# Stick-breaking attention: later blocks' column sums in four column groups, added into the softplus' last row

## The chip, the cores and the metric

The kernel runs on one core of a Trainium2 chip. The metric is the device time of one execution in microseconds (us). Five engines work side by side, each with a queue of its own: TensorE (PE; its weight loads are listed apart as PEld), VectorE (DVE), ScalarE (ACT), GpSimd (POOL) and SyncE (SP), which issues most of the DMAs. They meet only at semaphores.

## What is computed

The reference runs a two-layer block (stick-breaking attention beside differential attention, a hierarchical mixture of experts, a gated per-layer embedding) and then a hybrid mixer between two SwiGLU layers. 512 tokens, model width 1024, everything in float32. The change touches stick-breaking attention alone: 8 heads of width 64 in each of the two layers.

```python
for each block of 128 queries:
    z = einsum('bhqd,bhkd->bhqk', qb, k) * scale
    strict = key_idx[None, :] < q_idx[:, None]
    log_stay = where(strict, log_sigmoid(-z), 0.0)          # = -softplus(z)
    between = cumsum(log_stay, axis=3, reverse=True) - log_stay
    w = where(strict, exp(log_sigmoid(z) + between), 0.0)
    out = einsum('bhqk,bhkd->bhqd', w, v)
```

With sp = softplus(z) on the allowed keys, the logarithm of a weight at key m is z[m] minus the sum of sp over all keys i >= m. That is a triangular sum inside the key block of m and a plain column sum over each later key block.

## The kernel before

**Layout.** Logits stand transposed, keys on the 128 partitions, queries along the free dimension. A head has ten blocks of 128 keys by 128 queries on or under the diagonal, 1280 columns: columns 0 to 511 hold the four diagonal blocks, 512 to 895 the three blocks whose queries lie one block later, 896 to 1023 the one that lies three later, 1024 to 1279 the two that lie two later. Heads go in pairs, `2j` and `2j+1`, and a pair's logits fill six PSUM banks, three for each head.

**One pair.** `logits(j)` (L795) multiplies keys and queries of both heads. ScalarE's `soft` makes log(1 + exp(-|z|)) of each head in three passes over 1280 columns (Abs L2764, Exp L2766, Ln L2768). VectorE's `softplus` (L1717) adds max(z, 0) and writes sp to SBUF. GpSimd zeroes the forbidden half of the four diagonal blocks (L3095). VectorE's `suffix` (L1728, L1731) adds up the later key blocks of the queries that have more than one, into `rd`. TensorE's `log_weights` then adds to the logits in PSUM, in two steps of three matmuls each:

```python
for a, b in ((0, 512), (512, 1024), (1024, 1280)):
    pe.matmul(PSF[:, z + a:z + b], NTRI, sp[:, a:b], ...)
for a, b, src in ((512, 896, sp[:, P:512]), (896, 1024, rd[:, 256:384]), (1024, 1280, rd[:, 0:256])):
    mm = pe.matmul(PSF[:, z + a:z + b], NONES, src, ...)
```

`NTRI` (L807) is minus the triangular matrix; `NONES` (L809), all minus ones, takes the column sums of the later blocks from every row. A float32 matmul shows as two matmul instructions and two weight loads in the trace, so a head has twelve of each here. ScalarE's `weights` (L2776) takes the exponential, GpSimd masks it, and `values(j)` (L820) multiplies with the values.

**What sets the order.** Each engine's program is written out by hand. TensorE's goes round once per pair: `log_weights(2j)`, `log_weights(2j+1)`, a quarter of a gate projection (L634), `logits(j+1)`, the other three quarters, `values(j)`. So the projection is what stands between the logits of a pair and its use. The logits of the next pair need both heads' weights out of PSUM. VectorE's round is `softplus(2j)`, one gate tile (`take_gate`, L1659), `suffix(2j)`, `softplus(2j+1)`, the previous pair's result (`take_heads`, L1737), `suffix(2j+1)`. In the first pair the gate tile stands behind `suffix(0)`, and there is no `take_heads`. Each VectorE instruction waits for the one ahead of it.

Of the kernel before, what the change touches and what calls it, by code (L numbers as in the profile page):

```python
# [16 lines left out]
ALU = mybir.AluOpType  # L17
# [3 lines left out]
P = 128  # L21
# [9 lines left out]
SB_H, DA_H, HD = 8, 4, 64  # L31
# [120 lines left out]
KR_ROPES = MIX_ROPES + 5  # L152
LATENT_BANKS = (4, 6, 7)
# [25 lines left out]
def shape_constants():  # L179
# [4 lines left out]
    before = (i[:, None] < i[None, :]).astype(np.float32)  # L184

    mats = np.concatenate([ident, ones, -ones, ntri, before], axis=1)
# [40 lines left out]
def build_program(nc, A, out):  # L227
    with ExitStack() as ctx:
        def sb(name, shape, dt=F32):
# [21 lines left out]
        IDENT, ONES, NONES, NTRI, BEFORE = (MATS[:, i * P:(i + 1) * P] for i in range(5))  # L251
# [35 lines left out]
                 "pl_landed gain_landed x_low x_high x_landed pos_landed pos2_landed lam_exp rows_zeroed widx_ready tab_ready quads_ready quad_rows x_blocks warm_ready z_store part_done edge_sq edge_tile xsq_ready xsq_used res_scaled res_sum x_0 x_1 w_0 w_1 w_2 gates_scaled roped rep_landed kr_rows kr_full").split()  # L287
# [186 lines left out]
        def _(pe):  # L474
# [298 lines left out]
            def stick_breaking():  # L773
# [643 lines left out]
        def _(v):  # L1417
# [286 lines left out]
            def stick_breaking():  # L1704
# [3 lines left out]
                def softplus(h):  # L1708
                    z = (2 + 3 * (h % 2)) * 512
                    if h % 2 == 0:  # L1710
                        v.wait_ge(Q["z_ready"], now.next("z_ready"))
# [4 lines left out]
                    v.wait_ge(*now.prev())  # L1716
                    v.scalar_tensor_tensor(out=sp, in0=PSF[:, z:z + 1280], scalar=0.0, in1=SOFT[h % 2],  # L1717
                                           op0=ALU.max, op1=ALU.add)\
                        .then_inc(Q["sp_ready"], now.inc("sp_ready"))

                def suffix(h):
# [6 lines left out]
                    v.tensor_tensor(rd[:, 0:256], sp[:, 640:896], sp[:, 256:512], ALU.add)\  # L1728
                        .then_inc(Q["dve_step"], now.inc("dve_step"))
                    v.wait_ge(*now.prev())  # L1730
                    v.tensor_tensor(rd[:, 256:384], sp[:, 1152:1280], rd[:, 128:256], ALU.add)\  # L1731
# [827 lines left out]
        def _(act):  # L2559
# [188 lines left out]
            def stick_breaking():  # L2748
# [6 lines left out]
                def soft(h):  # L2755

                    z = (2 + 3 * (h % 2)) * 512
                    if h % 2 == 0:
                        act.wait_ge(Q["z_ready"], now.next("z_ready"))
                    if h >= 2:  # L2760
                        act.wait_ge(Q["sp_ready"], now.next("sp_ready"))
                    t = SOFT[h % 2]
                    act.wait_ge(*now.prev())
# [323 lines left out]
        def _(pool):  # L3087
# [11 lines left out]
            def softplus(h):  # L3099
                pool.wait_ge(Q["sp_ready"], now.next("sp_ready"))  # L3100
# [324 lines left out]
```

## Time and profile before

| What | Value |
|---|---|
| median of 3 runs | 2976.97 us (2975.96 to 2978.3) |
| the profiled execution | 2975.24 us, of which the span 2973.5 us |
| mean granted TensorE clock of the span | 0.999 of full speed |
| busy in the span | PE 2909.3 us (98%), DVE 1363.2 (46%), ACT 600.5 (20%), POOL 912.3 (31%) |
| stick-breaking on TensorE | from the first logits to the first scores of differential attention: 186.41 to 270.48 us in layer 0, 1019.70 to 1103.77 us in layer 1 |
| one pair of heads on TensorE | 18.95 us (215.32 to 234.26) |

The profile is one execution. Starts are us from the start of the span; a row's second number is the time from the start of its first instruction to the end of its last. A matmul's end lies somewhat behind the start of the next one, as they are pipelined: the pace of a stream is read from start to start. The other engines run one instruction at a time.

### The profile page before, as it was taken

Reading aid. Unit: us, or ns where it says so; the run is one execution under the profiler, and the core shown is the slowest. Engines: PE = TensorE matmul, PEld = TensorE weight load, DVE = VectorE, ACT = ScalarE, POOL = GpSimd, SP = SyncE. Lnnn points to the kernel's source line nnn. Section 1 sums busy time; section 2 is a strip of 40 time slices with the busy share of each in tenths; the row PEclk is TensorE's granted clock in tenths of the full one; section 3 lists DMA queues with packets and bytes.
Section 4 is the critical chain, followed back from the end, with each engine's and each line's share of the span. In section 5 each row is a group of like instructions: output and inputs, shape, how many; then the busy total and the mean of one; then the engine's idle time right before and its main releaser. Section 6 shows DMA issues by size and latency. Waiting matters only on the chain.

```text
span 2973.5 us, 31527 instructions
## 1 busy us (share of the span) xinstructions
PE 2909.3 (98%) x12298; PEld 1855.3 (62%) x12298; DVE 1363.2 (46%) x2249; ACT 600.5 (20%) x1034; POOL 912.3 (31%) x732
## 2 busy tenths in 40 slices
PE   9999999999999999999999999999999999999998
PEld 7865464333468754643333588888764445888887
DVE  6733543333436435432444554442674464644442
ACT  2035322000210263220001400001313351300000
POOL 5500022554124110215551154443310102344442
PEclk9999999999999999999999999999999999999999
DMA  5211125999622201249998222222321211222220
GB/s 192 86 71 43 43 92 197 389 389 394 244 71 87 84 29 57 71 155 372 378 375 332 81 89 85 85 86 86 112 77 57 71 43 57 86 85 85 85 99 29
DMA packets 84229, 412.78 MB, mean 139 GB/s; under 512 B 27620, under 2 KB 30096, under 8 KB 37616
## 3 DMA queue, kind: packets, MB, share of 16 engines
q1 hardware_dynamic: 57664, 387.57, 34.3%
q0 software_dynamic: 26416, 23.19, 2.4%
q8 instruction: 98, 1.61, 0.2%
q14 instruction: 51, 0.42, 0.0%
HBM read 513.38 MB, written 31.46 MB: 183 GB/s over the span
## 4 chain that ended last, share of the span: by engine, by line
PE 91%; DMA 4%; DVE 3%; issue 1%; ACT 1%; SPq 0%; POOL 0%; DVEq 0%; ACTq 0%
PE PS L1138 38%; PE PS L1070 9%; PE PS L634 8%; PE PS L1092 5%; PE PS L619 5%; PE PS L712 4%; PE PS L1311 4%; DMA ring<-in_experts_gu 3%; PE PS L592 3%; PE PS L867 1%; PE PS L551 1%; PE PS L807 1%; PE PS L924 1%; PE PS L995 1%; PE PS L933 1%
## 5 line engine op out<-in xcount | busy, mean ns | idle before, releaser
L3181 POOL TENSOR_TENSOR ATT<-ring 128x512 f32<-128x512 f32 (+1 forms) x97 | 126.1, 1300 | 1154.1 <-PE PS L1138 618.7
L1138 PE MATMUL PS<-G,ATT 128*128 128x256 f32 x1344 | 317.8, 379 | 0.0
L1138 PE MATMUL PS<-HT,ring 128*128 128x256 f32 x1376 | 313.8, 379 | 0.0
L1138 PE MATMUL PS<-G,ring 128*128 128x256 f32 x1216 | 287.6, 379 | 0.0
L1138 PEld LDWEIGHTS PS<-HT,ring 128*128 128x128 f32 x1376 | 261.2, 190 | 38.7 <-issue 3.2
L1138 PEld LDWEIGHTS PS<-G,ATT 128*128 128x128 f32 x1344 | 255.4, 190 | 36.0 <-issue 1.2
L634 PE MATMUL PS<-HT,ring 128*128 128x512 f32 x576 | 263.3, 600 | 0.0
L1138 PEld LDWEIGHTS PS<-G,ring 128*128 128x128 f32 x1216 | 231.1, 190 | 31.8 <-issue 0.5
L2892 ACT ACTIVATE TMP<-PS 128x256 f32<-128x256 f32 x91 | 34.9, 383 | 1048.8 <-PE PS L1138 931.7
L1070 PE MATMUL PS<-ring,G 128*64 128x512 f32 x1024 | 229.0, 596 | 9.4 <-DMA ring<-in_experts_gu 8.9
L634 PEld LDWEIGHTS PS<-HT,ring 128*128 128x128 f32 x576 | 104.5, 190 | 127.4 <-issue 120.9
L3189 POOL TENSOR_TENSOR ATT<-ring 128x512 f32<-128x512 f32 (+1 forms) x95 | 169.9, 1788 | 7.4
L3126 POOL DMA_INDIRECT G<-h_tokens,ATT x144 | 144.8, 1006 | 84.7 <-DVE G L2061 46.9
L1070 PEld LDWEIGHTS PS<-ring,G 128*64 128x64 f32 x1024 | 71.9, 137 | 143.5 <-issue 142.2
L2135 DVE TENSOR_TENSOR BIG<-PS,TMP 128x256 f32<-128x256 f32 x100 | 42.4, 424 | 257.2 <-ACT TMP L2892 254.3
L1092 PE MATMUL PS<-ring,G 128*64 128x512 f32 x512 | 116.3, 595 | 24.9 <-issue 17.4
L1138 PE MATMUL PS<-HT,ATT 128*128 128x256 f32 x560 | 132.5, 379 | 0.0
L3183 POOL TENSOR_TENSOR ATT<-ring 128x512 f32<-128x512 f32 (+1 forms) x95 | 127.9, 1347 | 0.0
L3186 POOL TENSOR_TENSOR ring<-ATT,ring 128x512 f32<-128x512 f32 (+1 forms) x97 | 125.3, 1292 | 7.6
L2070 DVE TENSOR_TENSOR G<-PS,G 128x256 f32<-128x256 f32 x48 | 20.4, 425 | 222.5 <-ACT G L2868 222.3
L2081 DVE TENSOR_SCALAR G<-PS,ATT 128x1024 f32<-128x1024 f32 x46 | 59.1, 1284 | 132.5 <-PE PS L1092 132.5
L2135 DVE TENSOR_TENSOR G<-PS,TMP 128x256 f32<-128x256 f32 x38 | 16.1, 425 | 221.2 <-ACT TMP L2892 220.6
(393 smaller groups left out, 4384.9 us busy)
## 6 DMA issues: line engine op xcount, KB each, us to landing
ring<-in_stream SPq DMA_DIRECT2D x163, 1024.0 KB, 4.8
ring<-in_experts_gu SPq DMA_DIRECT2D x128, 1024.0 KB, 9.6
ring<-in_experts_down SPq DMA_DIRECT2D x64, 1024.0 KB, 9.9
G<-expert_rows SPq DMA_DIRECT2D x8, 1024.0 KB, 7.5
h_tokens<-G POOLq DMA_DIRECT2D x4, 1024.0 KB, 4.4
G<-h_tokens,ATT POOLq DMA_INDIRECT x156, 7.0
XT<-in_xT SPq DMA_DIRECT2D x1, 1024.0 KB, 8.1
G<-in_pT POOLq DMA_DIRECT2D x2, 512.0 KB, 6.2
```

The lines of the kernel that those rows point to most:

```text
L619: mm = pe.matmul(units["ps"], w[:, k, c:c + P], rhs[:, k, :], start=k == 0, stop=k == nk - 1)
L634: mm = pe.matmul(units["ps"], w[:, k, c:c + P], rhs[:, k, :], start=k == 0, stop=k == KD - 1)
L712: mm = pe.matmul(product(g, name), y[:, k, s * P:(s + 1) * P], x[:, k * 256:(k + 1) * 256], start=k == 0 and name in ("P1", "P2", "P3", "P ...
L1070: mm = pe.matmul(PS[r, 4 + q % 2, :], XGT[:, q % 2, k * P + CAP * side:k * P + CAP * (side + 1)], ws[side][:, kk * 512:(kk + 1) * 512], st ...
L1092: mm = pe.matmul(PS[r, n, :], HIDT[:, q % 2, j * P + CAP * side:j * P + CAP * (side + 1)], ws[side][:, j * D + n * 512:j * D + (n + 1) * 512],
L1138: mm = pe.matmul(product(g, name), x[:, k * P:(k + 1) * P], y[:, k, :], start=first and k == 0 and name in opening, stop=last and k == h - ...
L1311: mm = pe.matmul(ps, w[:, k, m % 2 * P:(m % 2 + 1) * P], HP[:, k, :], start=k == 0, stop=k == KD - 1)
L3126: pool.indirect_dma_start(out=XG[:, q % 2, g * QD:(g + 1) * QD], out_offset=None, in_=HQR, in_offset=IOA(ap=quad[:, i:i + 1], axis=0), bou ...
L3181: pool.tensor_tensor(a["S1"], a["A21"], a["A22"], ALU.add)\
L3183: pool.tensor_tensor(a["S3"], a["A11"], a["A21"], ALU.subtract)\
L3186: pool.tensor_tensor(a["S2"], a["S1"], a["A11"], ALU.subtract)\
L3189: pool.tensor_tensor(a["S4"], a["A12"], a["S2"], ALU.subtract)\
```

## The change

1. `log_weights` begins with the later blocks' sums, 768 columns in four pieces of 192. Each piece goes through `INTO_LAST[:, 0:32]`, whose last column is ones and the rest zeros, into its own 32 partitions of PSUM, at the unused columns 1280 to 1471 of the head. Row 31 of each group holds the sums and the rows above are zero. `INTO_LAST` takes the place of `NONES` among the constants.
2. A new VectorE function, `add_later`, adds these 32 x 192 pieces onto the last 32 partitions of sp, columns 512 to 1279, in four instructions. The second and the fourth count up `rows_added`.
3. `NTRI` then does the whole rest, in four matmuls of 512, 384, 128 and 256 columns; the second waits for the first `rows_added`, the third for the second.
4. `softplus` is cut in two: columns 0 to 511 (`sp_diag`, for which GpSimd now waits) and 512 to 1279 (`sp_ready`).
5. VectorE's round becomes `take_heads(j-2)`, `softplus(2j)`, `suffix(2j)`, `softplus(2j+1)`, `add_later(2j)`, `suffix(2j+1)`, `take_gate`, `add_later(2j+1)`. `rd` is laid out in another order.
6. The Abs of both heads was on ScalarE before and is there after; in `soft` only the order of two waits differs.

```diff
+GROUP, LATER = 32, 192
...
+    into_last = np.zeros((P, P), np.float32)
+    into_last[:, GROUP - 1] = 1
...
                     pe.wait_ge(Q["suffix_ready"], now.next("suffix_ready"))
-                    for a, b in ((0, 512), (512, 1024), (1024, 1280)):
-                        pe.matmul(PSF[:, z + a:z + b], NTRI, sp[:, a:b], start=False, stop=False, skip_group_check=True)
-                    for a, b, src in ((512, 896, sp[:, P:512]), (896, 1024, rd[:, 256:384]), (1024, 1280, rd[:, 0:256])):
-                        mm = pe.matmul(PSF[:, z + a:z + b], NONES, src, start=False, stop=True, skip_group_check=True)
+                    for g, src in enumerate((sp[:, P:P + LATER], sp[:, P + LATER:512], rd[:, 0:LATER], rd[:, LATER:384])):
+                        mm = pe.matmul(PSF[GROUP * g:GROUP * (g + 1), z + 1280:z + 1280 + LATER], INTO_LAST[:, 0:GROUP],
+                                       src, start=False, stop=True, skip_group_check=True)
+                    mm.then_inc(Q["later_ready"], now.inc("later_ready"))
+                    for a, b, added in ((0, 512, 0), (512, 896, 1), (896, 1024, 1), (1024, 1280, 0)):
+                        if added:
+                            pe.wait_ge(Q["rows_added"], now.next("rows_added"))
+                        mm = pe.matmul(PSF[:, z + a:z + b], NTRI, sp[:, a:b], start=False, stop=True,
+                                       skip_group_check=True)
                     mm.then_inc(Q["lw_ready"], now.inc("lw_ready"))
...
-                    v.scalar_tensor_tensor(out=sp, in0=PSF[:, z:z + 1280], scalar=0.0, in1=SOFT[h % 2],
-                                           op0=ALU.max, op1=ALU.add)\
-                        .then_inc(Q["sp_ready"], now.inc("sp_ready"))
+                    for a, b, name in ((0, 512, "sp_diag"), (512, 1280, "sp_ready")):
+                        v.wait_ge(*now.prev())
+                        v.scalar_tensor_tensor(out=sp[:, a:b], in0=PSF[:, z + a:z + b], scalar=0.0,
+                                               in1=SOFT[h % 2][:, a:b], op0=ALU.max, op1=ALU.add)\
+                            .then_inc(Q[name], now.inc(name))
+
+                def add_later(h):
+
+                    z = (2 + 3 * (h % 2)) * 512 + 1280
+                    sp = ATT[3 * GROUP:P, (1280 * (1 + h % 2)):(1280 * (2 + h % 2))]
+                    v.wait_ge(Q["later_ready"], now.next("later_ready"))
+                    for g in range(4):
+                        c = slice(512 + LATER * g, 512 + LATER * (g + 1))
+                        name = ("dve_step", "rows_added")[g % 2]
+                        v.wait_ge(*now.prev())
+                        v.tensor_tensor(sp[:, c], PSF[GROUP * g:GROUP * (g + 1), z:z + LATER], sp[:, c], ALU.add)\
+                            .then_inc(Q[name], now.inc(name))
...
                 for j in range(SB_H // 2):
+                    v.wait_ge(Q["z_ready"], now.next("z_ready"))
+                    if j >= 2:
+                        take_heads(j - 2)
                     softplus(2 * j)
-                    if j:
-                        take_gate(FIRST_GATES + 1 + j, scaled=True)
                     suffix(2 * j)
-                    if j == 0:
-                        take_gate(FIRST_GATES + 1, scaled=True)
                     softplus(2 * j + 1)
-                    if j:
-                        take_heads(j - 1)
+                    add_later(2 * j)
                     suffix(2 * j + 1)
+                    take_gate(FIRST_GATES + 1 + j, scaled=True)
+                    add_later(2 * j + 1)
+                take_heads(SB_H // 2 - 2)
                 take_gate(FIRST_GATES + SB_TILES - 1, scaled=True)
...
-                pool.wait_ge(Q["sp_ready"], now.next("sp_ready"))
+                pool.wait_ge(Q["sp_diag"], now.next("sp_diag"))
```

The order of VectorE's instructions in the third pair of layer 0 before the change. PS is PSUM, ATT the buffer with the first head's softplus terms and all sp and rd, G the gates (and the second head's softplus terms).

```order
L1717 SCALAR_TENSOR_TENSOR ATT<-PS,ATT 128x1280
L1659 TENSOR_TENSOR G<-PS,RSTD 128x512
L1728 TENSOR_TENSOR ATT<-ATT 128x256
L1731 TENSOR_TENSOR ATT<-ATT 128x128
L1717 SCALAR_TENSOR_TENSOR ATT<-PS,G 128x1280
L1737 COPY BIG<-PS 128x512
L1728 TENSOR_TENSOR ATT<-ATT 128x256
L1731 TENSOR_TENSOR ATT<-ATT 128x128
```

The same pair on the same engine after it; lines are now those of the changed file (L1724 softplus, L1737 `add_later`, L1747 and L1750 `suffix`, L1667 gate tile, L1756 earlier result).

```order
L1756 COPY BIG<-PS 128x512
L1724 SCALAR_TENSOR_TENSOR ATT<-PS,ATT 128x512
L1724 SCALAR_TENSOR_TENSOR ATT<-PS,ATT 128x768
L1747 TENSOR_TENSOR ATT<-ATT 128x256
L1750 TENSOR_TENSOR ATT<-ATT 128x128
L1724 SCALAR_TENSOR_TENSOR ATT<-PS,G 128x512
L1724 SCALAR_TENSOR_TENSOR ATT<-PS,G 128x768
L1737 TENSOR_TENSOR ATT<-PS,ATT 32x192 x4
L1747 TENSOR_TENSOR ATT<-ATT 128x256
L1750 TENSOR_TENSOR ATT<-ATT 128x128
L1667 TENSOR_TENSOR G<-PS,RSTD 128x512
L1737 TENSOR_TENSOR ATT<-PS,ATT 32x192 x4
```

The four additions of the first head now stand behind the softplus of the second and ahead of the second's suffix; the gate tile stands ahead of the second head's additions; the copy of an earlier pair's result has gone to the front.

TensorE's `log_weights` of one head before, with the semaphores that its instructions wait for:

```order
L807 MATMUL PS<-ATT,MATS 128x512 [waits suffix_ready]
L807 MATMUL PS<-ATT,MATS 128x512
L807 MATMUL PS<-ATT,MATS 128x256
L809 MATMUL PS<-ATT,MATS 128x384
L809 MATMUL PS<-ATT,MATS 128x128
L809 MATMUL PS<-ATT,MATS 128x256
```

And after (L810 the column sums, L816 `NTRI`):

```order
L810 MATMUL PS<-ATT,MATS 32x192 [waits suffix_ready]
L810 MATMUL PS<-ATT,MATS 32x192 x3
L816 MATMUL PS<-ATT,MATS 128x512
L816 MATMUL PS<-ATT,MATS 128x384 [waits rows_added]
L816 MATMUL PS<-ATT,MATS 128x128 [waits rows_added]
L816 MATMUL PS<-ATT,MATS 128x256
```

One wait for VectorE per head has become three, with a stay on VectorE in between.

## Rows read from the trace of the kernel before

**Rows 1.** The page: the engines' busy times, and the chain that ended last.

```profile
PE 2909.3 (98%) x12298; PEld 1855.3 (62%) x12298; DVE 1363.2 (46%) x2249; ACT 600.5 (20%) x1034; POOL 912.3 (31%) x732
PE 91%; DMA 4%; DVE 3%; issue 1%; ACT 1%; SPq 0%; POOL 0%; DVEq 0%; ACTq 0%
```

**Rows 2.** TensorE in order of time: start, us, line, form, count, one pair.

```profile
207.64 5.42 PE L634 MATMUL PS<-HT,ring 128*128 128x512 f32 x12
...
215.32 2.42 PE L807 MATMUL PS<-ATT,MATS 128*128 128x512 f32 x6
217.57 1.46 PE L809 MATMUL PS<-ATT,MATS 128*128 128x384 f32 x6
218.87 2.33 PE L807 MATMUL PS<-ATT,MATS 128*128 128x512 f32 x6
221.04 1.46 PE L809 MATMUL PS<-ATT,MATS 128*128 128x384 f32 x6
222.34 1.88 PE L634 MATMUL PS<-HT,ring 128*128 128x512 f32 x4
```

**Rows 3.** ScalarE, same stretch: the pair's first and last softplus pass, a weights pass.

```profile
207.75 1.24 ACT L2764 ACTIVATE ATT<-PS 128x1280 f32<-128x1280 f32 x1 [2.92 <-PE PS L795]
...
214.26 1.27 ACT L2768 ACTIVATE G<-G 128x1280 f32<-128x1280 f32 x1
...
222.54 1.24 ACT L2776 ACTIVATE ATT<-PS 128x1280 f32<-128x1280 f32 x1 [1.57 <-PE PS L809]
```

**Rows 4.** VectorE, same stretch: the second head of the pair.

```profile
215.56 1.49 DVE L1717 SCALAR_TENSOR_TENSOR ATT<-PS,G 128x1280 f32<-128x1280 f32 x1 [0.70 <-ACT G L2768]
217.15 0.69 DVE L1737 COPY BIG<-PS 128x512 f32<-128x512 f32 x1
217.98 0.43 DVE L1728 TENSOR_TENSOR ATT<-ATT 128x256 f32<-128x256 f32 x1
218.44 0.29 DVE L1731 TENSOR_TENSOR ATT<-ATT 128x128 f32<-128x128 f32 x1
```

**Rows 5.** GpSimd, same stretch: the mask of the second head.

```profile
217.12 0.63 POOL L3095 TENSOR_SCALAR_AFFINE_SELECT ATT<-ATT 128x512 f32<-128x512 f32 x1 [3.24 <-DVE ATT L1717]
```

**Rows 6.** The first pair of layer 0: ScalarE's last softplus pass, TensorE behind log_weights.

```profile
195.40 1.27 ACT L2768 ACTIVATE G<-G 128x1280 f32<-128x1280 f32 x1
203.39 0.59 PE L634 MATMUL PS<-HT,ring 128*128 128x512 f32 x1
```

**Rows 7.** TensorE and its weight loads around the only matmuls 32 columns wide.

```profile
2117.58 2.74 PE L1335 MATMUL PS<-HT,ring 128*128 128x512 f32 x6
2120.25 1.92 PE L1344 MATMUL PS<-HT,ring 128*32 128x512 f32 x16
2122.10 2.21 PE L1138 MATMUL PS<-HT,ring 128*128 128x256 f32 x9
...
2120.25 0.16 PEld L1344 LDWEIGHTS PS<-HT,ring 128*32 128x32 f32 x8 [0.76 <-issue]
```

**Rows 8.** VectorE groups by form: count, busy us, mean ns, idle before.

```profile
L2488 DVE COPY HT<-PS 64x512 f32<-64x512 f32 x8 | 5.5, 689 | 2.3 <-PE PS L592 1.9
L1994 DVE TENSOR_TENSOR ATT<-ATT 128x192 f32<-128x192 f32 x2 | 0.7, 360 | 0.1
```

**Rows 9.** A wait of TensorE for VectorE in the first pair: both sides.

```profile
199.50 0.29 DVE L1731 TENSOR_TENSOR ATT<-ATT 128x128 f32<-128x128 f32 x1
199.84 0.70 PE L807 MATMUL PS<-ATT,MATS 128*128 128x512 f32 x1 [0.20 <-DVE ATT L1731]
```

**Rows 10.** Stretches: busy us (count) of PE, PEld, DVE, ACT, POOL, clock, DMA.

```profile
207.64:222.34 14.70, 14.70 (x79) 8.62 (x77) 5.80 (x8) 12.57 (x13) 1.90 (x3) 1.00 0.01 1
455.13:459.40 4.27, 3.05 (x14) 1.29 (x13) 2.76 (x4) 1.35 (x2) 0.00 (x0) 1.00 0.69 246
459.40:462.90 3.50, 3.50 (x19) 2.96 (x19) 2.50 (x11) 1.84 (x4) 0.00 (x0) 0.51 0.01 5
```

**Rows 11.** TensorE's waits: us in total, times, the longest.

```profile
PE PS L1092 <- issue: 17.4, 12, 1.9
```

More of the change, by code:

```diff
@@ L184, in shape_constants @@
     before = (i[:, None] < i[None, :]).astype(np.float32)
-    mats = np.concatenate([ident, ones, -ones, ntri, before], axis=1)
+    into_last = np.zeros((P, P), np.float32)
+    into_last[:, GROUP - 1] = 1
+    mats = np.concatenate([ident, ones, into_last, ntri, before], axis=1)
     da = np.zeros((P, S), np.float32)
@@ L250, in build_program @@
         SM = sb("SM", [P, 16])
-        IDENT, ONES, NONES, NTRI, BEFORE = (MATS[:, i * P:(i + 1) * P] for i in range(5))
+        IDENT, ONES, INTO_LAST, NTRI, BEFORE = (MATS[:, i * P:(i + 1) * P] for i in range(5))
         PS = ctx.enter_context(nc.psum_tensor("PS", [P, 8, 512], F32))
@@ L286, in build_program @@
                  "gate_scaled rf_ready sum2_ready x1_sum late_sum rtok_sum rtok_ready xp_ready pool_step unit_done wsum_ready t_ready hidden_ready m1_ready silu_done tile_done toep_landed "
-                 "pl_landed gain_landed x_low x_high x_landed pos_landed pos2_landed lam_exp rows_zeroed widx_ready tab_ready quads_ready quad_rows x_blocks warm_ready z_store part_done edge_sq edge_tile xsq_ready xsq_used res_scaled res_sum x_0 x_1 w_0 w_1 w_2 gates_scaled roped rep_landed kr_rows kr_full").split()
+                 "pl_landed gain_landed x_low x_high x_landed pos_landed pos2_landed lam_exp rows_zeroed widx_ready tab_ready quads_ready quad_rows x_blocks warm_ready z_store part_done edge_sq edge_tile xsq_ready xsq_used res_scaled res_sum x_0 x_1 w_0 w_1 w_2 gates_scaled roped rep_landed kr_rows kr_full sp_diag later_ready rows_added").split()
         Q = {n: ctx.enter_context(nc.semaphore(n)) for n in names}
@@ L1709, in softplus @@
                     z = (2 + 3 * (h % 2)) * 512
-                    if h % 2 == 0:
-                        v.wait_ge(Q["z_ready"], now.next("z_ready"))
                     v.wait_ge(Q["soft_ready"], now.next("soft_ready"))
@@ L1715, in softplus @@
                     sp = ATT[:, (1280 * (1 + h % 2)):(1280 * (2 + h % 2))]
-                    v.wait_ge(*now.prev())
-                    v.scalar_tensor_tensor(out=sp, in0=PSF[:, z:z + 1280], scalar=0.0, in1=SOFT[h % 2],
-                                           op0=ALU.max, op1=ALU.add)\
-                        .then_inc(Q["sp_ready"], now.inc("sp_ready"))
+                    for a, b, name in ((0, 512, "sp_diag"), (512, 1280, "sp_ready")):
[13 more added lines that the diff above has]
+                            .then_inc(Q[name], now.inc(name))
                 def suffix(h):
@@ L1727, in suffix @@
                     v.wait_ge(*now.prev())
-                    v.tensor_tensor(rd[:, 0:256], sp[:, 640:896], sp[:, 256:512], ALU.add)\
+                    v.tensor_tensor(rd[:, P:384], sp[:, 640:896], sp[:, 256:512], ALU.add)\
                         .then_inc(Q["dve_step"], now.inc("dve_step"))
                     v.wait_ge(*now.prev())
-                    v.tensor_tensor(rd[:, 256:384], sp[:, 1152:1280], rd[:, 128:256], ALU.add)\
+                    v.tensor_tensor(rd[:, 0:P], sp[:, 1152:1280], rd[:, 2 * P:384], ALU.add)\
                         .then_inc(Q["suffix_ready"], now.inc("suffix_ready"))
@@ L2757, in soft @@
                     z = (2 + 3 * (h % 2)) * 512
-                    if h % 2 == 0:
-                        act.wait_ge(Q["z_ready"], now.next("z_ready"))
                     if h >= 2:
@@ L2762, in soft @@
                     t = SOFT[h % 2]
+                    if h % 2 == 0:
+                        act.wait_ge(Q["z_ready"], now.next("z_ready"))
                     act.wait_ge(*now.prev())
```

## The prediction, made before the changed kernel ran

> **The bound.** I read the page first: TensorE is busy 98% of the span and is 91% of the chain that ended last [rows 1]. So time is gained where TensorE's stream gets shorter, and lost where TensorE is made to wait. Next I read TensorE in order of time through one pair of heads [rows 2]. There is no gap in it: the two `log_weights` stand from 215.32 to 222.34, 7.02 us, and the stretch from the pair's logits to the end of `log_weights` is 14.70 us of busy TensorE in 14.70 us [rows 10]. Last I read the engines that feed it. ScalarE's six passes run from 207.75 to 214.26 + 1.27 = 215.53 [rows 3], VectorE starts the second head's softplus at 215.56 and ends its suffix at 218.44 + 0.29 = 218.73 [rows 4], and TensorE starts that head's matmuls at 218.87 [rows 2]. The reader is to see that this chain, logits to ScalarE to VectorE to TensorE, is nearly as long as TensorE's own work beside it: 0.14 us separates them. In the first pair it is already late, and TensorE waits 0.20 us [rows 9]. VectorE's small share of busy time (5.80 of 14.70 us [rows 10]) therefore says nothing: its instructions for the second head stand on the path.
>
> **Saved on TensorE.** Three `NONES` matmuls, 768 columns, take 218.87 - 217.57 = 1.30 us [rows 2], 1.69 ns a column. In their place come eight matmul instructions of 192 columns in four column groups. The trace has such a stage: sixteen of 512 columns take 2122.10 - 2120.25 = 1.85 us, where six full ones ahead of them take 2.67 us [rows 7]. At 0.43 us each, sixteen in a row would be 6.9 us and four 1.72 us. The four groups thus run together, and 0.13 us is the price of entering and leaving the form. Mine: 2 x 0.16 + 0.13 = 0.45 us; the other bound is eight in a row, 1.30 + 0.13 = 1.43 us. I take 0.45, since the row has the same width and the same four groups. The first `NTRI` behind it loads its weights in the open: 0.70 us against 0.59 for a matmul of 512 columns [rows 9, 6], so 0.11 us. A head is 0.45 + 0.11 + 1280 x 0.00169 = 2.72 us of work instead of 3.51.
>
> **Added on VectorE.** An addition of 192 columns took 0.36 us from SBUF on 128 partitions [rows 8]. That form with 32 partitions and a PSUM input is not in the trace; a PSUM copy of 512 columns takes 0.69 us on 64 partitions as on 128 [rows 8, 4], so fewer partitions buy nothing. Bounds: 0.29 us (128 columns) and 0.43 us (256) [rows 4]; I take 0.36. Between two chained instructions lie 0.03 us (217.98 + 0.43 to 218.44), 0.10 where another engine is waited for too (217.05 to 217.15), 0.14 where two more semaphores are (217.84 to 217.98) [rows 4]. Softplus in two pieces: 0.69 for 512 columns, and for 768, at (1.49 - 0.69) / 768 = 1.04 ns a column, 0.96.
>
> The Trainium skill ("VectorE: DVE Perf Modes", The DRAIN you can't avoid) has each VectorE instruction followed by a drain of about its duration less 266 ns. That would be 0.16 us behind the 0.43 us suffix, where the trace shows 0.03 [rows 4], and 0.09 behind an addition. My sum goes by the rows; what a longer pause would cost is the third rival.
>
> **The sum.** One pair, in the clock of [rows 2 to 4]. Nothing ahead of 215.53 moves: ScalarE's passes start with the logits as before, and the Abs was and stays there, so that part of the change is worth nothing.
>
> - VectorE, second softplus: 215.56 + 0.69 + 0.03 + 0.96 = 217.24. The additions of the first head wait behind it: 217.34, then 4 x 0.36 + 3 x 0.03 to 218.87, the second done at 218.09.
> - TensorE, first head: sums and diagonal `NTRI` 215.32 + 0.45 + 0.11 + 0.86 = 216.74. It then idles until 218.09 + 0.05 = 218.14 (0.05 from VectorE's end to TensorE's start [rows 9]), 1.40 us. With 0.11 for the load and 0.65 for 384 columns it is at 218.90, waits again for 218.87 + 0.05, and ends at 218.92 + 0.11 + 0.65 = 219.68.
> - VectorE, second head's suffix, behind the additions: 218.87 + 0.14 + 0.43 + 0.03 + 0.29 = 219.76, where it was 218.73. The early mask (GpSimd's 0.63 us [rows 5] now beside the second softplus piece) gives back the wait that `take_heads` used to fill, no more. Then the gate tile, 219.86 to 220.55.
> - TensorE, second head: sums from 219.81, diagonal `NTRI` 220.26 to 221.23. The sums reach VectorE by some 220.37: 0.07 for the modelled end [rows 7] and 0.04 to the reader [rows 2, 3]. VectorE is with the gate tile, so a longer sum is hidden up to 0.28 us.
> - VectorE adds from 220.65: second addition at 221.40, fourth at 222.18.
> - TensorE: 221.40 + 0.05 + 0.11 + 0.65 = 222.21; 222.23 + 0.11 + 0.65 = 222.99.
>
> Before, this point was 222.34 [rows 2]: 0.65 us later. What follows is handed on whole: the next logits come 1.81 us behind, and the weights pass that they wait for has that time as before (1.24 us [rows 3]). In the first pair the softplus can start at 195.40 + 1.27 + 0.03 = 196.70 [rows 6], 18.86 earlier than in this one, so the end is 204.13 against 203.39 [rows 6]: 0.74 us. Two layers: 2 x (3 x 0.65 + 0.74) = 5.4 us. The moved `take_heads` and gate tiles are all taken before TensorE opens the PSUM bank they free; were one late, it would cost up to its 0.69 us [rows 4] per pair. On the profiled execution, 2975.24 us, this gives 2980.6; that execution lies 1.7 us under the median of the runs, so the predicted time is 2982.4 us, 0.18% slower.
>
> Bounds: eight additions lie on the path of a pair, so 0.07 us on each is 0.56 us a pair, 4.5 us in all: 2977.9 to 2986.9. The stalls lie so close to each other that 0.05 us of unseen latency at each of five waits adds 2 us.
>
> **Rivals.**
>
> 1. Faster: the waits are covered and TensorE keeps what it saves, 3.51 - 2.72 = 0.79 us a head, 16 heads, 12.6 us: 2964.3. For it: VectorE is idle for 60% of the stretch [rows 10] and the additions are small. Against it: the chain from 215.53 on leaves no room, and the additions of the first head stand ahead of the second head's suffix. It needs ScalarE's last pass 1.4 us earlier.
> 2. Slower: the column sums run one behind the other, eight in 1.43 us. From the moment they pass 220.65 (0.73 us long) they decide the second head: 219.81 + 1.43 + 0.11 = 221.35, 0.70 us a pair, 5.6 in all: 2988.0. The rows speak against it: loads and matmuls of the four groups run together [rows 7]. The Trainium skill ("TensorE: Matmul & The Clock Gate", Part 3: Packing small matmuls) says that a weight load overlaps running matmuls only if its row group differs; all four groups here share their rows, and by that rule the loads would queue. The trace does not agree: eight loads in 0.16 us [rows 7].
> 3. Slower: VectorE pauses 0.06 us longer behind each addition than the rows show, eight a pair, 3.8 us: 2986.2. Against it: 0.03 us behind an instruction of 0.43 us [rows 4].
> 4. Slower: the new idle of 1.4 us lets TensorE's clock fall. Behind 1.2 us of idle in a thin stretch the granted clock was 0.51 for 3.5 us [rows 10], which costs 1.7 us; once in each of eight pairs, 13.6 us and the 5.4: 2996. Against it: waits of up to 1.9 us elsewhere [rows 11], while the mean granted clock of the span is 0.999 (the table of the time before), room for some 6 us at half clock in all, of which that stretch is 3.5; and the work on both sides here is dense.
>
> **The numbers.** Forecast 0.79, rival 1 0.05, rival 2 0.07, rival 3 0.06, rival 4 0.03. The forecast's own range is 2979 to 2986. A change under 0.2% (5.95 us, the line at 2982.9) can't be told from none here, and the forecast lies 0.5 us inside it; I give it 0.49 for staying there and 0.30 for ending beyond. Slower: 0.30 + rivals 2 and 4 and most of 3, 0.45. Same: 0.50. Faster: 0.05. The range takes in rival 2 and the lower bound of the additions with some room for cover that I don't see: 2975 to 2989.
>
> **The signs.** Right: TensorE idles about 1.4 us in each pair behind the first head's diagonal `NTRI`, released by the second of the 32 x 192 additions; the second suffix ends 4.2 us behind the start of its softplus (3.17 before); a pair on TensorE lasts 19.6 us instead of 18.95; the eight column-sum instructions last about 0.45 us. Wrong: the idle is missing (rival 1), the additions are well off 0.36 us, the sums last over 0.7 us (rival 2), or the clock is below full between 196 and 260 us (rival 4).

## The result and the profile after

The changed kernel takes 2984.32 us (median of 8 runs, 2981.21 to 2987.41), the kernel before on the same chips 2977.52 us (2975.96 to 2980.5): 6.8 us more, a ratio of 1.0023 with a 95% interval of 1.0014 to 1.0032. It was predicted at 2982.4 us, and it lies in the range given. The forecast was the near side of the 0.2% line and the median fell just beyond it; the interval spans the line, so which side it is on is not settled.

The page of the profiled execution (2983.18 us): the span, the engines' busy times, and the chain that ended last, which answer to [rows 1].

```profile
span 2981.4 us, 31747 instructions
PE 2906.5 (97%) x12362; PEld 1843.2 (62%) x12362; DVE 1389.4 (47%) x2329; ACT 600.4 (20%) x1034; POOL 913.3 (31%) x732
PE 88%; DVE 5%; DMA 3%; ACT 3%; issue 1%; SPq 0%; DVEq 0%; ACTq 0%
```

TensorE is busy 2.8 us less and the span is 7.9 us longer. In the chain, VectorE has gone from 3% to 5% and ScalarE from 1% to 3%: the path of a pair now runs through them. TensorE's waits (us in total, times, longest) name the place:

```profile
PE PS L816 <- DVE ATT L1737: 11.3, 8, 1.8
```

`NTRI` (L816) waits for `add_later` (L1737), once in each of the eight pairs: 1.79 us in the first pair of each layer and 1.28 in the other six. TensorE in order of time through the pair that [rows 2] show, one line further on to the same point of the next pair:

```profile
208.10 5.42 PE L637 MATMUL PS<-HT,ring 128*128 128x512 f32 x12
...
215.78 0.53 PE L810 MATMUL PS<-ATT,MATS 128*32 128x192 f32 x8
216.24 1.12 PE L816 MATMUL PS<-ATT,MATS 128*128 128x512 f32 x2
218.65 1.71 PE L816 MATMUL PS<-ATT,MATS 128*128 128x384 f32 x6 [1.28 <-DVE ATT L1737]
...
223.51 1.88 PE L637 MATMUL PS<-HT,ring 128*128 128x512 f32 x4
...
243.16 0.59 PE L637 MATMUL PS<-HT,ring 128*128 128x512 f32 x1
```

And VectorE beside it, which answers to [rows 4]:

```profile
216.07 1.68 DVE L1724 SCALAR_TENSOR_TENSOR ATT<-PS,G 128x512 f32<-128x512 f32 x2 [1.31 <-ACT G L2788]
217.86 1.52 DVE L1737 TENSOR_TENSOR ATT<-PS,ATT 32x192 f32<-32x192 f32 x4
...
219.98 0.29 DVE L1750 TENSOR_TENSOR ATT<-ATT 128x128 f32<-128x128 f32 x1
220.38 0.69 DVE L1667 TENSOR_TENSOR G<-PS,RSTD 128x512 f32<-128x512 f32 x1
221.17 1.53 DVE L1737 TENSOR_TENSOR ATT<-PS,ATT 32x192 f32<-32x192 f32 x4
```

A pair takes 243.16 - 223.51 = 19.65 us, before 18.95. The reader is to see two things. TensorE stands still until 218.65 in the first head, as the additions come behind the second softplus. And the second suffix ends at 219.98 + 0.29 = 220.27, 4.20 us behind the start of its softplus, where it was 3.17.

Where the time went is read stage by stage. From its first logits to the first scores of differential attention, stick-breaking took 84.07 us in either layer. Now, by stretches (the length, then TensorE's busy time; the clock third from the end):

```profile
186.15:273.06 86.91, 80.19 (x529) 42.98 (x529) 37.23 (x74) 55.23 (x56) 10.15 (x16) 1.00 0.09 32
1021.96:1108.86 86.90, 80.19 (x529) 42.98 (x529) 37.21 (x74) 55.24 (x56) 10.15 (x16) 1.00 0.10 33
```

That is 2 x 2.84 = 5.7 us at a full clock, against 5.4 predicted. The remaining 2.2 us between the two spans lie elsewhere, mainly in the second layer's expert stage, from its first turning matmul to the first one behind it. Before:

```profile
1317.11 0.49 PE L1036 MATMUL PS<-MATS,G 128*128 128x128 f32 x2 [0.69 <-ACT HT L2839]
1622.88 1.10 PE L1311 MATMUL PS<-G,ring 128*128 128x512 f32 x2 [0.88 <-ACT G L2982]
```

After:

```profile
1322.38 0.83 PE L1044 MATMUL PS<-MATS,G 128*128 128x128 f32 x5 [0.69 <-ACT HT L2859]
1630.80 1.52 PE L1319 MATMUL PS<-G,ring 128*128 128x512 f32 x3 [0.88 <-ACT G L3002]
```

305.77 us have become 308.42. Whether the change does that was the first thing to test.

### The profile page after: what moved, and what is told of

Read it like the earlier page. It is cut to its first block, busy times and chain, and to the rows that moved or that the text cites. A ratio compares the mean times of both kernels' runs of the same rounds, so it can differ in the third digit from the quotient of the medians.

```text
span 2981.4 us, 31747 instructions
## 1 busy us (share of the span) xinstructions
PE 2906.5 (97%) x12362; PEld 1843.2 (62%) x12362; DVE 1389.4 (47%) x2329; ACT 600.4 (20%) x1034; POOL 913.3 (31%) x732
## 4 chain that ended last, share of the span: by engine, by line
PE 88%; DVE 5%; DMA 3%; ACT 3%; issue 1%; SPq 0%; DVEq 0%; ACTq 0%
PE PS L1146 38%; PE PS L1078 9%; PE PS L637 7%; PE PS L1100 5%; PE PS L715 4%; PE PS L622 4%; PE PS L1319 4%; PE PS L595 3%; DMA ring<-in_experts_gu 3%; PE PS L554 1%; PE PS L875 1%; PE PS L932 1%; PE PS L1003 1%; PE PS L941 1%; PE PS L542 1%
```

## The experiments

The theory: the path of a pair runs from the logits through ScalarE's six passes, the second softplus, the first head's additions, the second suffix and the second head's additions; TensorE's own saving is real but lies beside that path. A kernel's stick-breaking stage is, as above, the time from the first logits of a layer to the first scores of differential attention. The rivals are named with each run. Every run's ratio is to the kernel before on the same chip.

### The kernel before again (e0)

> The kernel before, unchanged, as a control. In the changed kernel's profile the two stick-breaking stages end 5.6 us later in all than before, and a further 2.9 us come in the second layer's expert stage, which the change doesn't touch. Theory (the chain through VectorE is the whole cost): the expert stage drifts by some us from one execution to the next whatever the kernel, so this control shows shifts of 1 to 3 us there against the first profile of before, none in stick-breaking, and a ratio of 1.000 within 0.001. Rival (the change slows the expert stage as well): the control's expert stage agrees with the first profile of before within 0.5 us.

Measured: 2977.0 us, ratio 0.9998 (0.9989 to 1.0008). The expert stage of the control:

```profile
1319.02 1.73 PE L1036 MATMUL PS<-MATS,G 128*128 128x128 f32 x13 [0.69 <-ACT HT L2839]
1626.89 1.52 PE L1311 MATMUL PS<-G,ring 128*128 128x512 f32 x3 [0.88 <-ACT G L2982]
```

307.87 us with not an instruction changed, 2.10 more than in the first profile of before. The stage drifts by itself, and the profile that the prediction rested on caught it low: the other kernels below that compute the whole took from 305.71 us (e6) to 310.37 (e9) there. The four of them that make all of the change's additions, e1, e4, e7 and e8, took 305.86, 305.86, 306.85 and 306.12, each less than this control, so the additions do not slow this stage. With that 5.7 us of the change are accounted for, and the rest of the measured 6.8 us lies within the spread of the runs; where it arises is not shown.

### The gate tile early (e1)

```diff
                     suffix(2 * j)
+                    if j:
+                        take_gate(FIRST_GATES + 1 + j, scaled=True)
                     softplus(2 * j + 1)
                     add_later(2 * j)
                     suffix(2 * j + 1)
-                    take_gate(FIRST_GATES + 1 + j, scaled=True)
                     add_later(2 * j + 1)
+                    if j == 0:
+                        take_gate(FIRST_GATES + 1, scaled=True)
```

> The changed kernel with the gate tile taken ahead of the second head's softplus, where VectorE waits for ScalarE anyway (in the first pair behind the last additions), so no longer between the second head's suffix and its additions. Theory (the second head's chain through VectorE sets the end): its additions start when the column sums arrive, 0.24 us earlier (0.53 + 0.07 us behind the sums' start instead of behind the gate tile); a pair on TensorE takes 19.41 us instead of 19.65, 8 x 0.24 = 1.9 us less than the changed kernel, ratio to before about 1.0016. Rival (TensorE's 1.3 us of idle in the first head is what costs, and the second head's end follows from it): that idle stays as it is and nothing is gained, 1.0023.

Measured: 2981.57 us, ratio 1.0015 (1.0005 to 1.0024). VectorE and TensorE at the second head:

```profile
220.96 1.53 DVE L1737 TENSOR_TENSOR ATT<-PS,ATT 32x192 f32<-32x192 f32 x4 [0.66 <-PE PS L810]
...
223.30 1.88 PE L637 MATMUL PS<-HT,ring 128*128 128x512 f32 x4
...
242.71 0.59 PE L637 MATMUL PS<-HT,ring 128*128 128x512 f32 x1
```

The pair takes 242.71 - 223.30 = 19.41 us, as expected; the additions now wait for the column sums instead of the gate tile. TensorE's idle in the first head is unchanged at 1.28 us, so the 0.24 us were won in the second head alone.

### VectorE's side alone (e2)

The changed kernel without `add_later`, with the matmuls of before in `log_weights` (INTO_LAST holds minus ones again).

> Only VectorE's and GpSimd's side of the change: softplus in two pieces, the early mask, the new places of take_heads and the gate tile; no additions, and TensorE's log_weights as before. Theory (the additions and their place are the whole loss): TensorE is dense again, a pair takes 18.95 us, the second suffix ends 2.6 us behind the start of its softplus instead of 3.17, and only the wait of 0.2 us in each layer's first pair goes: 0.4 us faster than before at most, ratio 1.000. Rival (the cut softplus and the moved tiles cost something themselves): pairs longer than 18.95 us, ratio over 1.0005.

Measured: 2976.76 us, ratio 0.9996 (0.9987 to 1.0006). VectorE in the second head:

```profile
214.80 1.68 DVE L1718 SCALAR_TENSOR_TENSOR ATT<-PS,G 128x512 f32<-128x512 f32 x2 [1.31 <-ACT G L2780]
...
217.08 0.29 DVE L1744 TENSOR_TENSOR ATT<-ATT 128x128 f32<-128x128 f32 x1
```

The suffix ends 2.57 us behind the start of its softplus, and from pair to pair TensorE takes 18.92 us. The cut softplus, the early mask and the moved tiles cost nothing; they shorten VectorE's part by 0.6 us, which a dense TensorE does not need. It is mainly the first pair of a layer, in which TensorE waited before, that gains: the stage takes 83.47 us in either layer instead of 84.07, 1.2 us less in all, where 0.4 at most was expected.

### Without the additions (e3)

> The changed kernel without the additions and without TensorE's waits for them: the later blocks' sums are made and left out of the result. Theory (TensorE's own saving is real, and the additions take it and more): log_weights takes 2.72 us a head, TensorE is dense, a pair takes 18.95 - 2 x 0.79 = 17.4 us, 16 heads give 12.6 us: about 2965, ratio 0.9958. Rival (the narrow matmuls or the change of form cost what the wide ones did, so that there was nothing to win): a pair of 18.5 us or more, ratio 0.999 or above.

Measured: 2990.0 us, ratio 1.0043 (1.0026 to 1.0060): slower, which by the total alone would speak for the rival. Read by stages it does not. TensorE at the same point of two pairs:

```profile
220.29 1.88 PE L637 MATMUL PS<-HT,ring 128*128 128x512 f32 x4
...
237.86 1.88 PE L637 MATMUL PS<-HT,ring 128*128 128x512 f32 x4
```

A pair takes 17.57 us, 1.38 less than before, and the two stages together 11.0 us less: the saving is real. It is short of the expected 17.4 by 0.2 us, which TensorE waits for the second suffix. So the chain through ScalarE and VectorE alone, 0.6 us shorter than before (e2), takes little of the saving; it takes over only with the additions on it. The time is lost much later, in the second layer's expert stage, which takes 328.26 us from 1307.12 on instead of 305.77, with two waits that before has not got:

```profile
PE PS L1076 <- DMA BIG<-in_experts_gu,ATT: 8.4, 1, 8.4
PE PS L1042 <- DMA G<-h_tokens,ATT: 5.2, 1, 5.2
```

The waits are 13.6 of these 22.5 us. TensorE is also busy for 290.62 us at a mean granted clock of 0.97 there, where before has 283.82 at 1.00. Both waits are for gathers that the routing addresses, and the routing is computed from an attention that lacks the later sums here; that this is what makes them late was not tested. This run's total says nothing about the change; its pairs do.

### The column sums twice (e4)

```diff
-    into_last[:, GROUP - 1] = 1
+    into_last[:, GROUP - 1] = 0.5
...
-                    for g, src in enumerate((sp[:, P:P + LATER], sp[:, P + LATER:512], rd[:, 0:LATER], rd[:, LATER:384])):
+                    for g, src in 2 * tuple(enumerate((sp[:, P:P + LATER], sp[:, P + LATER:512], rd[:, 0:LATER], rd[:, LATER:384]))):
```

> The changed kernel with every column-sum matmul issued twice and halves in place of ones in INTO_LAST (the same sums): 0.32 us more of TensorE's work a head. Theory (TensorE's side of the sums is hidden: behind the wait for the additions in the first head, behind the gate tile on VectorE in the second): the first head loses nothing, the second 0.1 us (its sums reach VectorE at 0.92 us behind their start, 0.08 behind the end of the gate tile), so 8 x 0.1 = 0.8 us over the changed kernel, ratio to before 1.0026. Rival (the sums' own length is on the path in both heads): 0.64 us a pair, 5.1 us, ratio 1.0040.

Measured: 2983.88 us, ratio 1.0020 (1.0011 to 1.0030). TensorE in order of time, the same pair:

```profile
216.00 0.86 PE L810 MATMUL PS<-ATT,MATS 128*32 128x192 f32 x16
...
218.86 1.71 PE L816 MATMUL PS<-ATT,MATS 128*128 128x384 f32 x6 [0.95 <-DVE ATT L1737]
...
223.80 1.88 PE L637 MATMUL PS<-HT,ring 128*128 128x512 f32 x4
...
243.54 1.88 PE L637 MATMUL PS<-HT,ring 128*128 128x512 f32 x4
```

Twice as many sums take 0.86 us instead of 0.53, 0.33 more. In the first head the idle in front of the additions swallows that, 0.95 us instead of 1.28. In the second it shows in part, as the gate tile hides some of it: the pair takes 243.54 - 223.80 = 19.74 us, 0.09 more. At the prediction's estimate of 0.16 us each, eight more sums one behind the other would have cost 1.28 us per head, so the four groups do run together, and the sums are not what makes the kernel slower.

### Only the second head by the new way (e5)

The first head of a pair keeps the `NTRI` and `NONES` matmuls of before, so no addition stands ahead of the second suffix. `NONES` is among the constants again, beside `INTO_LAST`. The condition on `h` in `log_weights` chooses, and in VectorE's loop the gate tile stands early, as in e1:

```diff
                     softplus(2 * j)
                     suffix(2 * j)
+                    if j:
+                        take_gate(FIRST_GATES + 1 + j, scaled=True)
                     softplus(2 * j + 1)
-                    add_later(2 * j)
                     suffix(2 * j + 1)
-                    take_gate(FIRST_GATES + 1 + j, scaled=True)
                     add_later(2 * j + 1)
+                    if j == 0:
+                        take_gate(FIRST_GATES + 1, scaled=True)
```

> The additions only in the second head of each pair; the first head with NONES as before. VectorE: softplus, suffix, gate tile of the first head early, no additions ahead of the second suffix. Theory (the loss is the first head's additions, which stand on VectorE ahead of the second head's suffix; in the second head alone the additions lie beside TensorE's first head and diagonal block): the second head's sums start as the first head ends, the additions end 0.1 to 0.3 us behind its diagonal block, and a pair takes 18.95 - 0.57 = 18.4 us; with the first pairs' wait gone 4.9 us less than before: about 2972.5, ratio 0.9984. Rival (any addition costs more than the sums save): a pair of 18.95 us or more, ratio 1.000 or above.

Measured: 2972.65 us, ratio 0.9982 (0.9973 to 0.9991), faster than before. TensorE through one pair and at the same point of the next, and VectorE's second suffix and additions:

```profile
217.72 0.53 PE L812 MATMUL PS<-ATT,MATS 128*32 128x192 f32 x8
...
220.66 1.88 PE L638 MATMUL PS<-HT,ring 128*128 128x512 f32 x4
...
239.17 1.88 PE L638 MATMUL PS<-HT,ring 128*128 128x512 f32 x4
...
216.65 0.29 DVE L1757 TENSOR_TENSOR ATT<-ATT 128x128 f32<-128x128 f32 x1
218.32 1.53 DVE L1744 TENSOR_TENSOR ATT<-PS,ATT 32x192 f32<-32x192 f32 x4 [1.38 <-PE PS L812]
```

The reader is to see that the suffix ends at 216.94, 0.78 us before TensorE comes to its sums at 217.72: in this pair TensorE does not wait for the chain from the logits. The pair takes 239.17 - 220.66 = 18.51 us, 0.44 less than before, where 0.57 was expected, and 0.90 less than e1, which has the same gate tile and the first head's additions besides. The first pair of a layer gains more: the stage takes 81.66 us in either layer, so the two together take 4.8 us less than before, against 4.9. What is missing sits at the end of the pair: the last matmuls run behind the additions (218.32 + 1.53 = 219.85, the end 0.81 us later), not behind TensorE's own columns. So the new form, which costs time where its additions stand ahead of the second suffix, gains some on the second head alone, with its additions behind that suffix.

### Only the first head by the new way (e6)

The opposite choice, with the changed kernel's order on VectorE and no `add_later(2 * j + 1)`.

> The additions only in the first head of each pair, in the changed kernel's order; the second head with NONES as before. Theory (as for the run before): the second suffix stays where the changed kernel has it, the second head then takes its full 3.5 us from there; a pair takes 18.95 + 1.1 = 20.05 us, 8 x 1.1 = 8.9 us over before, ratio 1.0030, so worse than both heads. Rival (the two heads lose alike): half of the changed kernel's 0.70 us a pair, ratio 1.0011.

Measured: 2987.07 us, ratio 1.0030 (1.0021 to 1.0040). TensorE at the same point of two pairs:

```profile
216.72 0.53 PE L812 MATMUL PS<-ATT,MATS 128*32 128x192 f32 x8
...
219.59 1.71 PE L818 MATMUL PS<-ATT,MATS 128*128 128x384 f32 x6 [1.28 <-DVE ATT L1744]
...
236.74 0.53 PE L812 MATMUL PS<-ATT,MATS 128*32 128x192 f32 x8
```

A pair takes 20.02 us where 20.05 was expected: the idle of 1.28 us is the changed kernel's, and the second head, in the old form, has nothing to win it back. With half of the additions a pair is longer than with all of them. It is the four that stand ahead of the second suffix.

In the second layer's first pair this run shows something more. TensorE waits 1.79 us there, as the changed kernel does, but behind the wait the clock is at the lower of its two levels (1.2 of 2.4 GHz); the changed kernel's six matmuls at the same place kept the upper one (e6, then the changed kernel; the clock is third from the end):

```profile
1038.63:1041.36 2.73, 2.73 (x7) 1.95 (x8) 2.11 (x5) 1.42 (x3) 0.00 (x0) 0.50 0.26 108
1034.84:1036.48 1.64, 1.64 (x7) 0.82 (x7) 1.41 (x4) 1.41 (x3) 0.00 (x0) 1.00 0.45 190
```

That is 2.73 us instead of 1.64. Why the clock fell in this execution and not in the other is not shown.

### The sums of both heads first (e7)

TensorE runs the column sums and the diagonal `NTRI` of both heads before the rest of either; VectorE adds for both behind the second suffix, and the gate tile stands early, as in e1.

```diff
                 for j in range(SB_H // 2):
+                    later_sums(2 * j)
+                    later_sums(2 * j + 1)
                     log_weights(2 * j)
                     log_weights(2 * j + 1)
...
                     softplus(2 * j + 1)
-                    add_later(2 * j)
                     suffix(2 * j + 1)
-                    take_gate(FIRST_GATES + 1 + j, scaled=True)
+                    add_later(2 * j)
                     add_later(2 * j + 1)
```

> All of the changed kernel's work in another order: VectorE makes the second head's suffix ahead of the first head's additions (gate tile early), TensorE does sums and diagonal block of both heads ahead of the rest of both. Theory (the order, not the work, is the loss): TensorE idles 1.5 us between the two heads' sums, then runs on to the end; a pair takes 18.95 - 0.13 = 18.8 us, with the first pairs' wait gone 1.4 us less than before, ratio 0.9995. Rival (eight additions a pair on VectorE are too many wherever they stand): a pair of 19.3 us or more, ratio 1.0010 or above.

Measured: 2979.54 us, ratio 1.0004 (0.9995 to 1.0014), no change from before. TensorE:

```profile
215.53 0.53 PE L813 MATMUL PS<-ATT,MATS 128*32 128x192 f32 x8
...
218.45 0.53 PE L813 MATMUL PS<-ATT,MATS 128*32 128x192 f32 x8 [1.33 <-DVE ATT L1760]
...
222.47 1.88 PE L637 MATMUL PS<-HT,ring 128*128 128x512 f32 x4
...
241.34 1.88 PE L637 MATMUL PS<-HT,ring 128*128 128x512 f32 x4
```

With no addition ahead of the second suffix, TensorE still stands for 1.33 us, now for the suffix itself (L1760). From 215.53 to 222.47 lie 6.94 us with 5.61 of work, where before had 7.02 of work: 1.41 us are saved and 1.33 waited, and the pair takes 241.34 - 222.47 = 18.87 us, where 18.8 was expected; the two stages together take 0.6 us less than before, too little for the total. So even free additions would leave the saving unused in this order: with the first head's work cut, TensorE arrives before ScalarE and VectorE have the second head.

### The waits' order in `soft` back (e8)

After e0 to e7 each pair of the changed kernel was still 0.05 us longer than the prediction's sum. The only edit that the sum had put at nothing and that lies ahead of the chain is the order of two waits before the Abs. In the source of before, `z_ready` (the logits) is waited for first and `sp_ready` second; the change writes them the other way round. In the program as built, the wait written first stands nearest to the instruction. ScalarE's rows in the two built programs, the wait named last standing nearest; before:

```order
47 L2764 ACTIVATE ATT<-PS 128x1280 [waits w_ready,sp_ready,z_ready]
```

and after:

```order
49 L2784 ACTIVATE ATT<-PS 128x1280 [waits w_ready,z_ready,sp_ready]
```

The trace shows what the order does. The Abs itself holds one wait, the nearest; the others are held by a semaphore instruction ahead of it on ScalarE's sequencer (ACTq). That instruction's shortest, median and longest time in ns, before and after:

```profile
L2763 ACTq EVENT_SEMAPHORE  x14: 17/17/38, 180.1 to 1082.8; - x14
L2783 ACTq EVENT_SEMAPHORE  x14: 17/17/2896, 179.8 to 1087.2; - x14
```

Before, it is done at once and the Abs waits for the logits itself; in the changed kernel it stands for up to 2.9 us, until the logits are there, and the Abs can only start behind it. The edit writes `z_ready`, the one that comes last, first again, and so nearest to the Abs:

```diff
+                    if h % 2 == 0:
+                        act.wait_ge(Q["z_ready"], now.next("z_ready"))
                     if h >= 2:
                         act.wait_ge(Q["sp_ready"], now.next("sp_ready"))
                     t = SOFT[h % 2]
-                    if h % 2 == 0:
-                        act.wait_ge(Q["z_ready"], now.next("z_ready"))
```

> The changed kernel with the order of ScalarE's two waits in soft as before. In the changed kernel ScalarE's first pass of a pair starts 0.17 us behind the start of the projection that follows the logits on TensorE, before 0.11 us, in every pair but the first of a layer. Theory (the pass waits for the logits in a semaphore instruction of its own ahead of it, no longer in the pass itself, and that step costs 0.05 us on the path of the pair): 0.11 us again, and a pair takes 19.60 us instead of 19.65; 6 x 0.05 = 0.3 us in all, too little for the median. Rival (the 0.05 us has another cause, such as the new order on VectorE): 0.17 us and 19.65 us stay.

Measured: 2981.86 us, a single execution, too little for the total; the trace decides. The changed kernel's Abs starts at

```profile
208.27 1.24 ACT L2784 ACTIVATE ATT<-PS 128x1280 f32<-128x1280 f32 x1 [2.97 <-PE PS L798]
```

0.17 us behind TensorE's next matmul (208.10). With the order of before (TensorE, then ScalarE):

```profile
208.06 5.42 PE L637 MATMUL PS<-HT,ring 128*128 128x512 f32 x12
215.74 0.53 PE L810 MATMUL PS<-ATT,MATS 128*32 128x192 f32 x8
...
235.35 0.53 PE L810 MATMUL PS<-ATT,MATS 128*32 128x192 f32 x8
...
208.18 1.24 ACT L2784 ACTIVATE ATT<-PS 128x1280 f32<-128x1280 f32 x1 [2.92 <-PE PS L798]
```

it is 0.12 us, as in before (207.75 - 207.64 = 0.11 [rows 2, 3]), and the pair takes 19.61 us instead of 19.65. That is the missing 0.05, within the rounding of the rows. It is so in all six pairs that are not the first of a layer: 0.17 us in the changed kernel, 0.12 in e8. The two stages together take 0.3 us less than in the changed kernel.

### A third wait (e9)

e5 with e8's order, and with the matmul of columns 896 to 1024 no longer behind the whole of `add_later`: the third addition is announced too, and that matmul waits for the third alone; the last one, columns 1024 to 1279, waits for the fourth.

```diff
-                        name = ("dve_step", "rows_added")[g % 2]
+                        name = ("dve_step", "rows_added")[g > 0]
...
-                        for a, b, added in ((0, 512, 0), (512, 896, 1), (896, 1024, 1), (1024, 1280, 0)):
+                        for a, b, added in ((0, 512, 0), (512, 896, 1), (896, 1024, 1), (1024, 1280, 1)):
```

> The kernel with the additions in the second head only, with ScalarE's order of waits as before, and a third wait: the third addition counts up rows_added too, so that the block of 128 columns waits for the third and the 256 columns for the fourth. Theory (what is left of idle TensorE in a pair is the 0.2 us between the end of the 384 columns and the fourth addition): that idle goes, a pair takes 18.51 - 0.05 - 0.2 = 18.26 us, about 2 us less than with the second head alone, ratio 0.9975. Rival (the idle has another releaser, or the extra wait costs its own start): a pair of 18.45 us or more, ratio 0.998.

Measured: 2970.75 us, ratio 0.9977 (0.9968 to 0.9986): quicker than the kernel before and the changed one. TensorE at the end of two pairs:

```profile
217.86 0.53 PE L812 MATMUL PS<-ATT,MATS 128*32 128x192 f32 x8
...
220.66 1.88 PE L638 MATMUL PS<-HT,ring 128*128 128x512 f32 x4
...
239.03 1.88 PE L638 MATMUL PS<-HT,ring 128*128 128x512 f32 x4
```

From the sums to the next projection it is 2.80 us instead of e5's 2.94, and a pair takes 18.37 us, 0.58 less than before. 18.26 was expected, and the miss is mine twice: the third wait gave 0.14 us and not 0.2, and the order of the waits gave nothing, because in e5 the second suffix is ready before TensorE comes, so ScalarE's start is not on the path there. The two stages take 81.09 us each, 6.0 us less than before in all.

## Why the prediction was right or wrong

- **The mechanism: right; the bound was put too tight.** The forecast said that the first head's additions stand ahead of the second suffix and that this path decides. The traces show it: `NTRI` waits for `add_later` in each pair, e5 takes the first head's additions off that path and turns the loss into a gain, and e6 leaves only them and has the longest pair, 20.02 us. What the answer to the first rival got wrong is that the chain from 215.53 on "leaves no room": without additions, in the same order, TensorE waits 0.2 us a pair and keeps 1.38 of the 1.58 us that two heads save by the sum (e3), as the change also takes 0.6 us out of VectorE's part (e2).
- **The idle of the first head: right.** 1.40 us was worked out and the trace has 1.28. The sum gave the diagonal `NTRI` 0.11 + 0.86 = 0.97 us, and its row has 1.12, as its end is modelled; that is 0.15 us less of idle, and 0.05 more comes from the Abs (below).
- **The second suffix: right.** It ends 4.20 us behind its softplus, against 4.2.
- **The additions: right.** Four take 1.52 to 1.53 us, so 0.355 each with 0.035 between them, against 0.36 and 0.03. Neither bound came into play, and the pauses of the third rival (0.06 us more) are not there.
- **The column sums: right in size.** From 215.78 to 216.24 it is 0.46 us, against 0.45. e4 excludes the second rival: a second set costs 0.33 us, far from the 1.28 that eight in a row would take by the estimate.
- **The clock: right.** The two stretches hold a granted clock of 1.00, so the fourth rival is out for the profiled execution: waits of 1.28 us, six times, and of 1.79, twice, left it where it was. It was not out of the question: in e6 one of the two waits of 1.79 us was followed by 2.73 us at 0.50. Whether executions without a profile lost time so is not shown.
- **The edit in `soft` at nothing: wrong.** The step reads "Nothing ahead of 215.53 moves", with the Abs put at nothing. The two waits in front of it changed places, the one for the logits moved out of the Abs into a semaphore instruction, and the Abs starts 0.05 us later; e8 gives it back. In six of the eight pairs (the first of a layer has no `sp_ready` to wait for) that is 0.3 us. The pair came to 0.70 us longer instead of 0.65, and the stage to 5.7 us instead of 5.4. The diff showed those lines, and I had read them as a move without a cost since the set of waits was the same.
- **The first pair: near.** From ScalarE's last softplus pass to the projection it took 0.73 us longer in the first layer and 0.72 in the second, against 0.74.
- **The first rival: out, and its condition well sized.** It asked for ScalarE's last pass 1.4 us earlier; in e7, where no addition stands ahead of the second suffix, TensorE waits 1.33 us for that suffix.
- **The chances: the near side of the line was the likelier by little, and the median fell on the other.** The stage accounts for 5.7 us, 0.19%, and the measured ratio is 0.23% with an interval from 0.14% to 0.32%. With the stages alone it would have stayed on the near side, even with the step above. What put the median beyond the line is then the executions' own spread, of which the expert stage is one part (e0); that is argued and not shown, and which side of the line the median fell on was luck. The prediction had put 1.7 us between its profile and the median and no more for drift.

## What to carry to other kernels

When two engines' paths are within 0.14 us of each other, read both through the place of the change before work is moved from one to the other: here 1.38 us a pair was kept with nothing added to the other path (e3), and 0.70 lost with eight additions on it. New work of a shared engine goes behind the instruction that the next stage waits for: the new form cost 1.07 us per pair in the first head alone, with its additions ahead of the second head's suffix (e6), and gave 0.44 to 0.58 in the second head alone, behind it (e5, e9). Of several waits, let the instruction itself hold the one that ends last; in this kernel's source that is the one written first, and the built program or the trace shows which it is.

## What the hardware showed that was not expected

- The order of two waits has a price. With the same two semaphores, the Abs starts 0.05 us sooner when it holds the one that comes last itself than when a semaphore instruction ahead of it does (e8, 0.12 against 0.17 us).
- The second layer's expert stage took 305.77 and 307.87 us in two executions of one unchanged kernel (e0), a difference of about a third of the change's effect on the whole.
- One and the same wait of 1.79 us left TensorE's granted clock at 1.00 in the changed kernel and was followed by 2.73 us at 0.50 in e6.
- Eight column sums with 128 rows in, 32 columns of weights and 192 columns of data cost 0.46 us on TensorE in four column groups, and a further eight 0.33 us (e4).
